# Output projection with the weights as the stationary operand, and a head norm that lets go of its raw heads earlier

**Profiler page.** How to read it: one execution, slowest core, us unless ns; L and a number is a source line. 1 busy time by engine, 2 the same in 40 slices (tenths; PEclk the granted TensorE clock), 3 DMA queues, 4 the chain that set the end, 5 groups by cost and what they waited for, 6 DMA issues and landing times.

```text
span 2007.5 us, 43723 instructions
## 1 busy us (share of the span) xinstructions
PE 1828.5 (91%) x15201; PEld 1695.2 (84%) x15201; DVE 823.7 (41%) x1115; ACT 638.2 (32%) x1189; POOL 1170.9 (58%) x1062
## 2 busy tenths in 40 slices
PE   5999999999999899998797988889798989887999
PEld 3999999999999899997796877787686778776999
DVE  4323332133231362353665554645554555456100
ACT  3333333333343343334332232323323232323000
POOL 1666666666667566663655545455464646463886
PEclk9999999999999999998998999999998989898999
DMA  8678888888734465564534667566666665664542
GB/s 229 200 252 259 264 257 262 259 262 264 253 129 153 123 235 182 172 195 144 161 105 132 187 192 200 178 192 208 187 196 190 196 185 180 181 195 126 192 135 72
DMA packets 274434, 385.57 MB, mean 192 GB/s; under 512 B 18711, under 2 KB 210604, under 8 KB 273836
## 3 DMA queue, kind: packets, MB, share of 16 engines
q1 hardware_dynamic: 269226, 375.53, 60.6%
q10 hardware_dynamic: 5156, 9.39, 1.3%
HBM read 375.46 MB, written 25.90 MB: 200 GB/s over the span
## 4 chain that ended last, share of the span: by engine, by line
POOL 30%; issue 26%; PE 24%; DMA 10%; DVE 5%; SPq 4%; POOLq 1%; ACT 1%; DVEq 0%; ACTq 0%
POOL w_lo L525 27%; PE ps L598 21%; DMA wring<-in_w_qz 8%; PE ps L602 3%; POOL w_hi L531 2%; SPq L440 2%; DVE big L1134 1%; SPq L435 1%; DMA big<-in_cache_kv 1%; POOLq L524 1%; DVE big L1138 1%; DMA wring<-in_w_out_b 1%; DVE big L1139 0%; DVE big L1345 0%; SPq L416 0%
## 5 line engine op out<-in xcount | busy, mean ns | idle before, releaser
L525 POOL TENSOR_TENSOR w_lo<-wring,w_hi 128x512 fp32r<-128x512 f32 x736 | 976.4, 1329 | 438.4 <-ACT w_hi L1375 416.2
L598 PE MATMUL ps<-hn_hi,w_hi 128*128 128x320 f32 (+1 forms) x2512 | 813.2, 324 | 32.4 <-DVE hn_lo L1027 22.2
L598 PE MATMUL ps<-hn_lo,w_hi 128*128 128x320 f32 (+1 forms) x2512 | 788.0, 314 | 0.0
L598 PE MATMUL ps<-hn_hi,w_lo 128*128 128x320 f32 (+1 forms) x2512 | 787.7, 314 | 0.0
L598 PEld LDWEIGHTS ps<-hn_hi,w_hi 128*128 128x128 f32 (+1 forms) x2512 | 481.9, 192 | 48.5 <-issue 31.8
L598 PEld LDWEIGHTS ps<-hn_lo,w_hi 128*128 128x128 f32 (+1 forms) x2512 | 482.2, 192 | 1.5 <-issue 0.6
L598 PEld LDWEIGHTS ps<-hn_hi,w_lo 128*128 128x128 f32 (+1 forms) x2512 | 481.2, 192 | 0.7
L1375 ACT CAST w_hi<-wring 128x512 fp32r<-128x512 f32 x480 | 295.5, 620 | 569.2 <-PE ps L598 565.5
L531 POOL TENSOR_SCALAR w_hi<-wring 128x512 fp32r<-128x512 f32 x256 | 170.2, 665 | 362.8 <-DMA wring<-in_w_qz 298.3
L598 PE MATMUL ps<-w_hi,hn_hi 128*128 128x256 f32 (+1 forms) x672 | 191.7, 285 | 6.9 <-DVE hn_lo L1027 6.8
L598 PE MATMUL ps<-w_lo,hn_hi 128*128 128x256 f32 (+1 forms) x672 | 189.8, 282 | 0.0
(11 more groups left out here) (152 smaller groups left out, 1486.4 us busy)
## 6 DMA issues: line engine op xcount, KB each, us to landing
wring<-in_w_in_a SPq DMA_DIRECT2D x128, 512.0 KB, 6.0
big<-in_cache_kv SPq DMA_DIRECT2D x128, 512.0 KB, 5.3
wring<-in_w_qz SPq DMA_DIRECT2D x192, 256.0 KB, 3.3
wring<-in_cache_kv SPq DMA_DIRECT2D x192, 256.0 KB, 3.8
wring<-in_w_kv SPq DMA_DIRECT2D x48, 512.0 KB, 3.6
wring<-in_w_out_a SPq DMA_DIRECT2D x32, 512.0 KB, 3.4
wring<-in_w_qz SPq DMA_DIRECT2D x32, 512.0 KB, 3.9
wring<-in_state_win SPq DMA_DIRECT2D x64, 256.0 KB, 4.3
```

The lines of the kernel that those rows point to most:

```text
L525: nc.gpsimd.tensor_tensor(w_lo[:, h], raw, as_f32(w_hi[:, h]), ALU.subtract).then_inc(split_out, 1)
L598: return nc.tensor.matmul(out, lhsT, rhs, start=start, stop=stop, **kw)
```

**Old kernel.**

| | before |
|---|---|
| median of 3 runs | 2005.82 us |
| profiled execution, its own time | 2009.29 us |
| span from the first to the last instruction | 2007.5 us |
| PE busy (matmul) | 1828.5 us, 91% |
| PEld busy (weight load) | 1695.2 us, 84% |
| POOL busy | 1170.9 us, 58% |
| DVE busy | 823.7 us, 41% |
| ACT busy | 638.2 us, 32% |
| mean granted TensorE clock | 0.960 of 2.4 GHz |

**Task.**

```python
# shared keys and values (3 branches), and the queries
k = rope(rms_norm(kv[:, :, :, 0], g_k[:, None, :]), pos)
q = rope(rms_norm(u[..., :HD].reshape(B, T, N_KV, GRP, HEAD_DIM), g_q), pos)
# the end of the attention layer
def nsa_out(x, o3, zg, w_out):
    o = (o3.reshape(B, T, N_BRANCH, N_HEADS, HEAD_DIM) * zg).sum(axis=2)
    return x + o.reshape(B, T, N_HEADS * HEAD_DIM) @ w_out
```

**Modification.** The output projection takes `half_unit`: weights stationary, 320 tokens streaming, features on the partitions in PSUM banks 0 to 3. DVE adds the residual and writes the sum to `xst`; six transposes (`turn`) bring it to tokens on partitions in banks 4 to 7, after the second granule of the next unit; ACT empties them with two copies. ACT makes `w_hi` (`lead_out`), POOL only `w_lo`. In the head norm the products with the sine go to `rs`, and `squares(q)` waits for the scaling of pair q - 1 (`kn_out`) and for its head sums (`hs_full`) only; DVE waits for its own `rope_out` at the end of a pair.

```diff
@@ POOL, output projection
-            for n in range(8):
-                for g in range(2 * HALF * n, 2 * HALF * (n + 1)):
...
-                    split(G_OUT + g, slot[m][:, g % GPS * GK:(g % GPS + 1) * GK, :], g % HS)
...
-                nc.gpsimd.tensor_copy(xst[n % 2], xT[:, 2 * n:2 * n + 2, :]).then_inc(xst_out, 1)
+            with pool.Fori(0, 16 * HALF // (WS * GPS)) as j:
+                for g in range(WS * GPS):
+                    rest_of(j * (WS * GPS) + (G_OUT + g), slot[g // GPS][:, g % GPS * GK:(g % GPS + 1) * GK, :], g % HS)
@@ PE, output projection (the nest of 18 matmuls and the 6 of the residual go)
+            def turn(u):
+                pe.wait_ge(x2_out, u + 1)
+                if u >= 2:
+                    pe.wait_ge(y_free, u - 1)
+                for tt, (t0, nt) in enumerate(TOK):
+                    for j in range(2):
+                        last = tr(ps[0:nt, Y_BANK + 2 * (u % 2) + tt // 2, tt % 2 * UNIT + j * P:tt % 2 * UNIT + (j + 1) * P], xst[u % 2][:, j, t0:t0 + nt])
+                last.then_inc(y_full, 1)
+            pe.wait_ge(ots_out, 1)
+            for u in range(8):
+                if u >= 2:
+                    pe.wait_ge(x2_out, u - 1)
+                for half in range(2):
+                    half_unit(G_OUT + (2 * u + half) * HALF, 2 * (u % 2), half, GATED if u == 0 else 0,
+                              (lambda: turn(u - 1)) if half == 0 and u else None)
+                if u == 0:
+                    pe.wait_ge(ots_out, 4)
+            turn(7)
@@ DVE, head norm
-                link(v.scalar_tensor_tensor(out=kn, in0=raw, scalar=gain, in1=rs, op0=ALU.mult, op1=ALU.mult))
+                v.scalar_tensor_tensor(out=kn, in0=raw, scalar=gain, in1=rs, op0=ALU.mult, op1=ALU.mult).then_inc(kn_out, 1)
+                dve.wait_ge(kn_out, q + 1)
...
-                v.tensor_tensor(sq[0:64], kn[64:128], two(sinT[64:128]), ALU.mult)
+                v.tensor_tensor(rs[0:64], kn[64:128], two(sinT[64:128]), ALU.mult)
...
+                dve.wait_ge(rope_out, 1 + q + 1)
@@ DVE, behind the last rest(q, GATED, gated)
+            dve.wait_ge(x1_back, 16)
+            for u in range(8):
+                dve.wait_ge(w_used, HS + G_OUT + 2 * HALF * (u + 1))
+                if u >= 2:
+                    dve.wait_ge(y_full, u - 1)
+                v.tensor_tensor(xst[u % 2], xT[:, 2 * u:2 * u + 2, :], ps[:, 2 * (u % 2):2 * (u % 2) + 2, 0:NT], ALU.add).then_inc(x2_out, 1)
@@ ACT, squares
-                act.wait_ge(rope_out, q + 1)
+                if not isinstance(q, int) or q:
+                    act.wait_ge(kn_out, q)
+                    act.wait_ge(hs_full, q)
@@ ACT, output projection
+            def lead_out(lo, hi):
+                for g in range(lo, hi):
+                    if g % GPS == 0:
+                        act.wait_ge(w_full[g // GPS % WS], 16 * ((G_Z + g) // (WS * GPS) + 1))
+                    act.wait_ge(w_used, G_OUT + g + 1)
+                    s.copy(w_hi[:, g % HS], slot[g // GPS % WS][:, g % GPS * GK:(g % GPS + 1) * GK, :]).then_inc(hi_out, 1)
-            lead(GATED, gated, lambda q: (ots_out, q // 2 + 1))
+            lead(GATED, gated, lambda q: (ots_out, q // 2 + 1), lambda q: lead_out(q, q + 1) if q < HS else None)
+            done = HS
             for n in range(8):
+                upto = min(16 * HALF, 2 * HALF * (n + 1) + HS + 3)
+                lead_out(done, upto)
+                done = upto
                 act.wait_ge(y_full, n + 1)
...
-                for tt, (t0, nt) in enumerate(TOK):
-                    ins = s.copy(ysb[n % 2][0:nt, tt, :], ps[0:nt, 3 * (n % 2) + tt, 0:UNIT])
+                s.copy(ysb[n % 2][:, 0:2, :], ps[:, Y_BANK + 2 * (n % 2), :].rearrange("p (t c) -> p t c", t=2))
+                s.copy(ysb[n % 2][0:NS, 2, :], ps[0:NS, Y_BANK + 2 * (n % 2) + 1, 0:UNIT]).then_inc(y_free, 1)
```

More of the change, by code:

```diff
@@ L246, in build @@
         CS_BANKS = (5, 6, 7, 3)
+        Y_BANK = 4
         KT_BANKS, VT_BANKS = (2, 3, 1), (6, 7, 0)
@@ L269, in build @@
         cs_store, x1_store, kv_store, wcopy = (sem(n) for n in ("cs_store", "x1_store", "kv_store", "wcopy"))
-        sqr_out, hs_full, hv_out, hsd_out, rope_out, kcp_out = (sem(n) for n in (
-            "sqr_out", "hs_full", "hv_out", "hsd_out", "rope_out", "kcp_out"))
+        sqr_out, hs_full, hv_out, hsd_out, kn_out, rope_out, kcp_out = (sem(n) for n in (
+            "sqr_out", "hs_full", "hv_out", "hsd_out", "kn_out", "rope_out", "kcp_out"))
         kt_full, kt_out, vt_out = sem("kt_full"), sem("kt_out"), sem("vt_out")
@@ L283, in build @@
         x1_back = sem("x1_back")
-        ots_out, xst_out, y_full, y_free = sem("ots_out"), sem("xst_out"), sem("y_full"), sem("y_free")
+        ots_out, x2_out, y_full, y_free = sem("ots_out"), sem("x2_out"), sem("y_full"), sem("y_free")
         y_stored = [sem("y_stored0"), sem("y_stored1")]
@@ L515, in _ @@
             pool.sem_inc(m_free, 1)
-            pool.sem_inc(y_free, 2)
             for count in (zc_used, b_used, kc_out, vc_out, kct_out, zu_free, m_full, kcp_out, kt_full, h_used, y_out, rope_out):
@@ L582, in _ @@
             step(B - 1, False)
-            for n in range(8):
-                for g in range(2 * HALF * n, 2 * HALF * (n + 1)):
-                    m = g // GPS % WS
-                    if g % GPS == 0:
-                        pool.wait_ge(w_full[m], 16 * ((G_Z + g) // (WS * GPS) + 1))
-                    split(G_OUT + g, slot[m][:, g % GPS * GK:(g % GPS + 1) * GK, :], g % HS)
-                if n == 0:
-                    pool.wait_ge(x1_back, 16)
-                pool.wait_ge(y_free, n + 1)
-                nc.gpsimd.tensor_copy(xst[n % 2], xT[:, 2 * n:2 * n + 2, :]).then_inc(xst_out, 1)
+            with pool.Fori(0, 16 * HALF // (WS * GPS)) as j:
+                for g in range(WS * GPS):
+                    rest_of(j * (WS * GPS) + (G_OUT + g), slot[g // GPS][:, g % GPS * GK:(g % GPS + 1) * GK, :], g % HS)
         @block.tensor
@@ L1134, in head_norm @@
                 link(v.reciprocal(rs, rs))
-                link(v.scalar_tensor_tensor(out=kn, in0=raw, scalar=gain, in1=rs, op0=ALU.mult, op1=ALU.mult))
+                v.scalar_tensor_tensor(out=kn, in0=raw, scalar=gain, in1=rs, op0=ALU.mult, op1=ALU.mult).then_inc(kn_out, 1)
+                dve.wait_ge(kn_out, q + 1)
                 two = lambda a: a.unsqueeze(1).to_broadcast([a.shape[0], 2, NT])
                 v.tensor_tensor(ra, kn, two(cosT[:]), ALU.mult)
-                v.tensor_tensor(sq[0:64], kn[64:128], two(sinT[64:128]), ALU.mult)
-                link(v.tensor_tensor(sq[64:128], kn[0:64], two(sinT[0:64]), ALU.mult))
+                v.tensor_tensor(rs[0:64], kn[64:128], two(sinT[64:128]), ALU.mult)
+                link(v.tensor_tensor(rs[64:128], kn[0:64], two(sinT[0:64]), ALU.mult))
                 before()
                 for o, sel in outs_[:-1]:
-                    v.tensor_tensor(o, sel(ra), sel(sq), ALU.add)
+                    v.tensor_tensor(o, sel(ra), sel(rs), ALU.add)
                 o, sel = outs_[-1]
-                v.tensor_tensor(o, sel(ra), sel(sq), ALU.add).then_inc(rope_out, 1)
+                v.tensor_tensor(o, sel(ra), sel(rs), ALU.add).then_inc(rope_out, 1)
+                dve.wait_ge(rope_out, 1 + q + 1)
             with dve.Fori(0, 3) as i:
-                link.enter(i, 6)
+                link.enter(i, 4)
                 for gp in range(2):
@@ L1169, in _ @@
             with dve.Fori(0, 2) as i:
-                link.enter(i, 12)
+                link.enter(i, 8)
                 for u in range(4):
@@ L1573, in _ @@
                     act.wait_ge(y_stored[n % 2], 32 * (n // 2))
-                for tt, (t0, nt) in enumerate(TOK):
-                    ins = s.copy(ysb[n % 2][0:nt, tt, :], ps[0:nt, 3 * (n % 2) + tt, 0:UNIT])
-                ins.then_inc(y_free, 1)
-                act.wait_ge(y_free, 2 + n + 1)
+                s.copy(ysb[n % 2][:, 0:2, :], ps[:, Y_BANK + 2 * (n % 2), :].rearrange("p (t c) -> p t c", t=2))
+                s.copy(ysb[n % 2][0:NS, 2, :], ps[0:NS, Y_BANK + 2 * (n % 2) + 1, 0:UNIT]).then_inc(y_free, 1)
+                act.wait_ge(y_free, n + 1)
                 cols = slice(n * UNIT, (n + 1) * UNIT)
```

**Predicted.** Waits and low clock bound the queries, PE's matmul count the output projection; savings 20 + 0.7 + 23.5 = 44.2 us from 2009.29 gave 1965.1, with the median 3.5 lower 1961.6, say 1962; range 1955 to 1974.

**Outcome.** Faster: a run takes 2.4% less time than it did.

The changed kernel takes 1957.9 us (median of 4 runs, 1956.2 to 1963.1) against 2005.7 before: ratio 0.976, 95% interval 0.975 to 0.978. Run once more on another occasion (E12) it took 1959.5 against 2004.0, ratio 0.977 (0.975 to 0.979). So 44 to 48 us are saved; 1962 was predicted, within 1955 to 1974. The profiled execution took 1963.1 by its own time, the slowest of the four, and its span is 1961.3 us.

What follows compares the result with a forecast made beforehand.

Steps and rivals of the forecast that it cites:

- PE's path: Queries, pairs 6 to 12: 48 granules 84.5, 6 head sums 7.4, one squaring 1.4, in all 93.3 us.
- the deductions: Queries: DVE falling behind, PE idle and low clock lower the best 22.8 us saved to 15 to 23, taken 20.
- The last interval: Queries, up to DVE's first step for pair 13: DVE's, 3.1 + 11.8 + 0.2 = 15.1 us.
- A late pair: Queries: a late pair costs DVE 15.5 us against PE's unit of 15.3, so DVE falls slowly behind.
- The clock's 8.0 us: Queries before the change: 8.0 of 131.2 us left after granules, head sums and waits, put down to low clock.
- Keys and values: Head norm of keys and values: PE's wait is 0.7 us there; saved 0.7 (0 to 2).
- the body: Output projection from granule 8: units of 14.8 us, 3.85 shorter; last copy ends at about 1979.4 against 2004.35.
- the front: Output projection's start: granule 8 waits for weights behind x1, hiding the first unit's gain; some 4 us idle, 1.0 deducted.
- The first: Queries: DVE sets the pace, every two-input step costing 1.0 more; 14 us saved there, 1968 in all; 22%.
- The second: Output projection: ACT's emptying, 2.0 us a unit, shows as PE wait; 9.5 saved instead of 23.5, 1976; 8%.
- The third: Head norm's change gives nothing, the wait moving whole from ACT to DVE and root; 1982; 5%.
- The fourth: Slower: output projection's w_hi ring does not run ahead; 3.9 us a granule, some 2082 in all; 3%.

Runs made afterwards that it cites:

- E12: The changed kernel itself, unchanged, run again on another occasion: 1959.5 us against 2004.0 for the kernel before, ratio 0.977.
- E3: Changed kernel with only ACT's squares waiting again for rope_out of the pair before: 1978.2 us against 2003.5 for the kernel before.
- E2: Changed kernel with the head norm as before, so the output projection's half alone: 1979.2 us against 2003.5, ratio 0.988.
- E1: Kernel before with only the head norm's half of the change: 1982.7 us against 2003.5, ratio 0.989.
- E7: Changed kernel, but ACT makes w_hi of the output projection's first four granules before rounding the first piece: 1962.2 us against 2005.1 for the kernel before.
- E4: Changed kernel with DVE making the product with the cosine twice for each pair: 1964.5 us against 2003.5 for the kernel before.
- E5: Changed kernel without one of DVE's two products with the sine for each pair: 1960.0 us against 2005.1 for the kernel before.
- E6: Changed kernel, but POOL makes both w_hi and w_lo in the output projection: 1965.4 us against 2005.1 for the kernel before.
- E10: Changed kernel, w_hi of granules 0-7 earlier, x1's load behind granules 8-11's, DVE's rests ahead of the next gating step: 1956.5 us against 2003.0 before.

**Why the prediction was right, and where it was not.**

**Head norm, PE's path: right.** From the end of pair 6's head sums to that of pair 12 I had 93.3 us; it took 1046.34 - 953.24 = 93.1. The wait for scaling is never felt; the squaring of pairs 9 and 13 is (1.91 and 1.39, 1.4 each was expected). E3 shows that this one wait carried the gain.

**Head norm, the deductions: wrong.** I took 20 of 15 to 23 saved; 24.6 were (24.7 from the end of the sums), outside the step's own bounds. Of that excess 2.4 is chance of the trace of before; beside E2 it is 22.2, inside them and still above what I took. The failed steps are the ones that I subtracted and the last interval. "Up to 3 us of PE idle at the fifth granule behind pair 9": none. "Up to two spells of low clock at 2 us each": none here, the granted clock was 1.00 over the stretch; one spell of 1.6 came in three later traces. The last interval was to be DVE's, 15.1 us; it was 13.4, PE's own, because POOL was done with the last unit and DVE's steps for pair 12 were short. A late pair cost DVE 15.15 (pair 7) and 15.32 (pair 11) and not 15.5. The clock's 8.0 us I had found as a remainder of before; they went with the waits. That each long stall costs clock was too broad: in the kernel before, by the intervals to the next head sums less their waits and the changed kernel's times, PE's wait of 2.24 us ahead of pair 8's head sums cost 0.1 of clock, and the same 2.24 ahead of pair 12's cost 1.6.

**Keys and values: undersized.** 0.7 taken, 1.8 measured (in E1 too): the intervals between a branch's two pairs went from 17.0 to 16.7, and the first from 17.7 to 16.7.

**Output projection, the body: right.** Units 14.8 predicted, 14.73 measured; from granule 8 to the last copy 106.7 predicted (1979.4 - 1872.7), 106.0 measured (1852.06 to 1958.09), against 131.7 before.

**Output projection, the front: undersized.** That granule 8 sets the clock of all that follows, behind x1's load, was right, and the gap ahead of it is there (1.62). I had expected 4 us of idle at granule 4 (1.86 came) and 1.0 us of loss from w_lo beside DVE's gating. It was 2.7: granule 8 begins 28.1 us behind the first gating step before, 30.8 after. The load of x1 is issued 1.7 later: w_lo met the first four rests of the heads (3.1 more) and the second gating step (0.6 more), while the next rests and the fourth gating step, now free of POOL, gave back 2.0. E7 shows that cause. The other 1.0 comes from x1's load, which took 9.2 us from issue to landing before and takes 10.3 now; why is not shown. With 0.5 for a low clock that did not come, 23.5 were taken and 23.0 measured.

**The sum.** 44.2 predicted, 46.2 in the traces, 44.4 and 47.8 in the medians. The misses (queries +4.6, keys +1.1, output projection -0.5, loop +2.4 of chance) are partly paid by the 5.6 us between the stretches. So the whole came out closer than its parts, and that is luck: 2.4 of the queries' 4.6 and all of the loop's are chance of single traces, and so are 4.3 of the 5.6. The stretch before pair 0 took 726.6 us before and 728.7 in the changed trace, but 725.5 to 728.1 in the twelve others; that between pairs 5 and 6 took 71.5 and 73.7, but 70.7 to 73.0 in them.

**The rivals.** The first (DVE sets the pace, 1968) was right that the contention grows (scaling took 1.82 beside POOL for pairs 7 and 8, though 0.89 to 1.01 for the other pairs from 6 to 12), but E4 and E5 put PE in the lead. The second (emptying not hidden) fell: between two turns PE has no wait. The third fell with E1 and E3. The fourth would need 2.6 us a granule; 1.76 came.

**What to carry to other kernels.**

When one engine waits for another's last step, look which earlier step really frees the buffer; a scratch tile that moves elsewhere can take a whole chain off the path, and it gives back the low clock that its waits caused as well. Count matmuls by streamed columns: twelve of 320 take 1.76 us where eighteen of 256 took 2.13 (a unit of before less its residual, (18.67 - 1.63) / 8), and check that the engines that feed them keep the new pace (E6). Compare stretches between fixed instructions, not whole times, when an unchanged stage moves by more than the effect; and take more than one trace of each kernel, since one stretch of before was 2.4 us long by chance and the low clock moved others by 1.4 to 1.6.

**What was not expected of the hardware.**

Four of DVE's two-input steps beside POOL's w_lo took 4.80 us where they take 1.70 alone, nearly three times as long; the products of the head norm had shown 1.80 against 0.82. And a PE gap of the same 1.91 us, ahead of the head sums of pair 9, costs clock in 3 of the 10 traces that have it (E5, E7, E10) and not in the others. In the changed kernel the head sums of pair 10 follow those of pair 9 by 18.8 us; in E5, E7 and E10 by 20.3 to 20.4, though the gap is the same and nothing there differs between E7 and the changed kernel. The window over that place, in E7 (columns as above, the clock behind POOL's):

```profile
985.00:1010.00 25.00, 23.09 (x144) 22.05 (x143) 23.62 (x17) 9.86 (x16) 17.46 (x12) 0.93 0.43 118
```

A clock of 0.93 over 25 us is 1.75 us of PE's work lost, near the difference of 1.6. What decides between the two I can't say.
